# Sliding-window score unit on VectorE: both masked copies ahead of both row maxima, with the maxima in PSUM

### What does this kernel compute?

```python
s = jnp.einsum('bnqkgd,bnjkd->bkgnqj', qb, kb).astype(jnp.float32) * (hd ** -0.5)
diff = W + qi - kj                       # W = 128, keys: previous block and own block
win = (diff >= 0) & (diff < W)
s = jnp.where(mask[None, None, None], s, -jnp.inf)
m = jnp.maximum(jnp.max(s, -1, keepdims=True), sink)
p = jnp.exp(s - m)
p = p / (jnp.sum(p, -1, keepdims=True) + jnp.exp(sink - m))
o = jnp.einsum('bkgnqj,bnjkd->bnqkgd', p.astype(v.dtype), vb)
```

### What was edited?

In a score unit, VectorE now issues the two masked copies back to back, then the two row maxima. The maxima go into four columns of the second bank's previous-block half, whose scores have been used by then, in place of the SBUF tile `mrow`; `negm` reads them from there. The first maximum waits for both copies. The bank numbers of TensorE's units are moved into a table; their values stay.

```diff
-        mrow = creg.put("mrow", [128, 16])
...
                 cs = kslot(t)
+                views = [banks[bank_of[("sc", t, u, g)]][:, :].rearrange("p (i s k) -> p i s k", i=2, s=2) for g in range(2)]
+                rowmax = views[1][:, 0, 1 - cs, 0:4].rearrange("p (g i) -> p g i", g=2)
                 for g in range(2):
-                    view = banks[bank_of[("sc", t, u, g)]][:, :].rearrange("p (i s k) -> p i s k", i=2, s=2)
-                    cur, prev = view[:, :, cs, :], view[:, :, 1 - cs, :]
+                    cur, prev = views[g][:, :, cs, :], views[g][:, :, 1 - cs, :]
                     done(ve.copy_predicated(out=cur, mask=pmask.bitcast(I32).unsqueeze(1).to_broadcast([128, 2, 128]), data=prev), v_cp, t, u, g)
-                    after(v_cp, t, u, g)
-                    if t == 1:
+                if t == 1:
+                    for g in range(2):
+                        cur = views[g][:, :, cs, :]
+                        after(v_cp, t, u, g)
                         done(ve.tensor_tensor(out=cur, in0=cur, in1=mbias[:, :].unsqueeze(1).to_broadcast([128, 2, 128]), op=ALU.add), v_cp, t, u, g, "b")
-                        after(v_cp, t, u, g, "b")
-                    done(ve.tensor_reduce(out=mrow[:, 8 * g + 2 * u:8 * g + 2 * u + 2], in_=cur, axis=mybir.AxisListType.X, op=ALU.max), v_cp, t, u, g, "m")
+                for g in range(2):
+                    after(v_cp, t, u, *((g, "b") if t == 1 else (g,)))
+                    if g == 0:
+                        after(v_cp, t, u, 1)
+                    done(ve.tensor_reduce(out=rowmax[:, g, :], in_=views[g][:, :, cs, :], axis=mybir.AxisListType.X, op=ALU.max), v_cp, t, u, g, "m")
                 after(v_cp, t, u, 1, "m")
...
-                done(ve.scalar_tensor_tensor(out=heads(negm), in0=heads(mrow), scalar=-SSCALE, in1=heads(nsink), op0=ALU.mult, op1=ALU.min), v_m, t, u)
+                done(ve.scalar_tensor_tensor(out=heads(negm), in0=rowmax, scalar=-SSCALE, in1=heads(nsink), op0=ALU.mult, op1=ALU.min), v_m, t, u)
                 if u == 3:
                     after(v_m, t, u)
                     if t:
                         after(v_den, t - 1, 2)
                     done(ve.tensor_tensor(out=esum[:, :], in0=negm[:, :], in1=sink2[:, :], op=ALU.add), v_m, t, "e")
```

More of the change, by code:

```diff
@@ L137 @@
 POOL_STEP = [("kv", "s", 0), ("ga", "t", 1), ("zl", "s", 0), ("ln1", "w", 0), ("ln", "n", 0), ("qb", "s", 1), ("D", "s", 0), ("y", "t", 0)]
+BANK = {"kv": 0, "lra": 0, "z": 0, "Lc": 0, "pt0": 0, "pt1": 4, "kT": 0, "kqT": 6, "A": 7, "U": 4, "o": 6, "sc0": 4, "sc1": 6, "sc2": 4, "sc3": 4,
+        "pv0": 6, "pv1": 5, "pv2": 7, "qT": 6, "y": 4, "xT": 6}
 LAST, PREV, UP0 = NSUB - 1, NSUB - 2, 11
@@ L446, in build @@
             (PE_STEP, PE_JOIN), (ACT_STEP, ACT_JOIN), (DVE_STEP, DVE_JOIN), (POOL_STEP, POOL_JOIN)))
-        PE_MIX, ACT_MIX, DVE_MIX, POOL_MIX = PE_MIX + PE_TURN + FFN, ACT_MIX + ACT_TURN + FFN, DVE_MIX + DVE_TURN + FFN, POOL_MIX + POOL_TURN + FFN
+        PE_MIX, ACT_MIX, DVE_MIX, POOL_MIX = (mix + turn + FFN for mix, turn in (
+            (PE_MIX, PE_TURN), (ACT_MIX, ACT_TURN), (DVE_MIX, DVE_TURN), (POOL_MIX, POOL_TURN)))
         norms = [("p",) + (g * 4 + s,) for name, g, s in DVE_RUN if name == "ln"] + [("ln", 0)] + [(name, i) for name, i, a in DVE_MIX if name in ("ln", "ln1")]
@@ L817, in xT @@
                 for half in range(2):
-                    bkb = take(6 + half, ("xT", n, half), *((a_hT, n) if half == 0 else (v_hT, n)))[:, :].bitcast(BF16)
+                    bkb = take(BANK["xT"] + half, ("xT", n, half), *((a_hT, n) if half == 0 else (v_hT, n)))[:, :].bitcast(BF16)
                     for c in range(4):
@@ L837, in lra @@
             def lra(s, a):
-                bkb = take(0, ("lra", s), a_lra, s)[:, :].bitcast(BF16)
+                bkb = take(BANK["lra"], ("lra", s), a_lra, s)[:, :].bitcast(BF16)
                 te.wait_ge(v_lo.sem, v_lo.of(s))
@@ L844, in kv @@
                 te.wait_ge(v_hT.sem, v_hT.of(s))
-                proj(("kv", s), s, w_sm[:, :, :], v_ropek, s, ring=0)
+                proj(("kv", s), s, w_sm[:, :, :], v_ropek, s, ring=BANK["kv"])
             def z(s, a):
-                bk = take(0, ("z", s), v_ls, s)
+                bk = take(BANK["z"], ("z", s), v_ls, s)
                 te.wait_ge(a_lra.sem, a_lra.of(s))
@@ L887, in D_ @@
                 done(te.matmul(bk[:, :], lhsT=tri[:, :], rhs=zl[:, :], start=False, stop=True), p_mix, "D", s, 0)
-                bk = take(0, ("Lc", s), v_ein, s)
+                bk = take(BANK["Lc"], ("Lc", s), v_ein, s)
                 for h in range(4):
@@ L894, in kqT_ @@
             def kqT_(t, a):
-                bkb = take(6, ("kqT", t), a_kqT, t)[:, :].bitcast(BF16)
+                bkb = take(BANK["kqT"], ("kqT", t), a_kqT, t)[:, :].bitcast(BF16)
                 te.wait_ge(v_km.sem, v_km.of(t))
@@ L902, in A_ @@
             def A_(t, a):
-                bk = take(7, ("A", t), v_AT, t)
+                bk = take(BANK["A"], ("A", t), v_AT, t)
                 te.wait_ge(a_kqT.sem, a_kqT.of(t))
@@ L911, in U_ @@
                 for i in range(2):
-                    bk = take(4 + i, ("U", t, i), v_U, t, 2 * i + 1)
+                    bk = take(BANK["U"] + i, ("U", t, i), v_U, t, 2 * i + 1)
                     for h in (2 * i, 2 * i + 1):
@@ L921, in o_ @@
                 for i in range(2):
-                    bk = take(6 + i, ("o", t, i), v_ya, t, 2 * i + 1)
+                    bk = take(BANK["o"] + i, ("o", t, i), v_ya, t, 2 * i + 1)
                     for h in (2 * i, 2 * i + 1):
@@ L929, in sc @@
             def sc(t, u):
-                bks = [take((6 if u == 1 else 4) + g, ("sc", t, u, g), a_P, t, u) for g in range(2)]
+                bks = [take(BANK["sc%d" % u] + g, ("sc", t, u, g), a_P, t, u) for g in range(2)]
                 if u == 0:
@@ L941, in pt @@
             def pt(t, i):
-                bkb = take(4 if i or t == LAST else 0, ("pt", t, i), v_PT, t, i)[:, :].bitcast(BF16)
+                bkb = take(BANK["pt%d" % i] if t < LAST else 4, ("pt", t, i), v_PT, t, i)[:, :].bitcast(BF16)
                 te.wait_ge(a_P.sem, a_P.of(t, 2 * i + 1))
@@ L950, in pv @@
                 te.wait_ge(v_PT.sem, v_PT.of(t, i))
-                own = take(6 - i, ("pv", t, i), v_tb, t, i)
+                own = take(BANK["pv%d" % i], ("pv", t, i), v_tb, t, i)
                 if i == 0:
-                    take(7, ("pv", t, 2), v_tb, t, 2)
+                    take(BANK["pv2"], ("pv", t, 2), v_tb, t, 2)
                 shared = banks[bank_of[("pv", t, 2)]]
@@ L964, in swaT @@
                 if s >= 0:
-                    bkb = take(6, ("qT", s), a_qT, s)[:, :].bitcast(BF16)
+                    bkb = take(BANK["qT"], ("qT", s), a_qT, s)[:, :].bitcast(BF16)
                     te.wait_ge(g_qtm.sem, g_qtm.of(s))
@@ L970, in swaT @@
                     done(m, p_mix, "qT", s)
-                bkb = take(0, ("kT", s), a_kT, s)[:, :].bitcast(BF16)
+                bkb = take(BANK["kT"], ("kT", s), a_kT, s)[:, :].bitcast(BF16)
                 te.wait_ge(g_ktm.sem, g_ktm.of(s))
@@ L975, in y @@
             def y(t, a):
-                bkb = take(4, ("y", t), a_yT, t)[:, :].bitcast(BF16)
+                bkb = take(BANK["y"], ("y", t), a_yT, t)[:, :].bitcast(BF16)
                 te.wait_ge(g_y.sem, g_y.of(t))
```

### What did one profiled run look like?

The page is one execution under the profiler, slowest core; times in us unless marked ns, Lnnn a source line. Parts: engine busy times, 40 slices in busy tenths (PEclk is TensorE's granted clock), DMA queues, the critical chain, the costliest instruction groups (busy, mean ns, idle before and its releaser), DMA issues.

```text
span 2571.2 us, 50801 instructions; the slowest of 8 cores (2559.7 to 2571.2 us)
## 1 busy us (share of the span) xinstructions
PE 2313.6 (90%) x14222; PEld 1127.8 (44%) x14222; DVE 1945.1 (76%) x3889; ACT 1548.3 (60%) x3353; POOL 1160.6 (45%) x1572
## 2 busy tenths in 40 slices
PE   1888888988988889888888887899999999999998
PEld 1333344444444444444444443444444444444443
DVE  4567757787787787787777776788787878787786
ACT  1666556666666666666666666555564646455562
POOL 1222053444543544444444443455555555545554
PEclk9799989999999999999999998899999999999999
DMA  9998132434521221210000005442112111202111
GB/s 166 181 167 162 42 91 40 73 59 65 79 42 34 50 49 27 50 42 18 34 34 22 30 34 163 127 126 72 58 50 69 39 66 34 82 26 74 42 42 50
DMA packets 75881, 174.49 MB, mean 68 GB/s; under 512 B 7500, under 2 KB 44748, under 8 KB 74920
## 3 DMA queue, kind: packets, MB, share of 16 engines
q1 hardware_dynamic: 48616, 128.21, 15.2%
q0 software_dynamic: 26992, 43.03, 13.4%
HBM read 180.14 MB, written 51.40 MB: 90 GB/s over the span
## 4 chain that ended last, share of the span: by engine, by line
PE 61%; ACT 13%; DVE 11%; issue 9%; DMA 3%; POOL 1%; DVEq 1%; ACTq 0%; another core or an unknown queue 0%; SPq 0%; POOLq 0%
PE bank L1028 23%; PE bank L830 14%; PE bank L1040 11%; ACT E L1061 3%; ACT P L1061 3%; DMA w_ga<-w_ada 2%; DVE U L1659 2%; DVE negm L1635 2%; DVE mrow L1629 1%; ACT L1061 1%; PE bank L945 1%; PE bank L753 1%; PE bank L771 1%; DVE bank L1624 1%; ACT sq L1061 1%
## 5 line engine op out<-in xcount | busy, mean ns | idle before, releaser
L1028 PE MATMUL bank<-h2T,w_up 128*128 128x512 bf16 x2816 | 614.6, 381 | 3.2 <-DVE h2T L1788 1.3
L1028 PEld LDWEIGHTS bank<-h2T,w_up 128*128 128x128 bf16 x2816 | 275.8, 98 | 338.5 <-issue 11.1
L1040 PE MATMUL bank<-w_down_sb,fbuf 128*128 128x512 bf16 x1408 | 307.6, 379 | 0.1
L1827 DVE SCALAR_TENSOR_TENSOR acc<-bank,cw,acc 128x510 f32<-128x510 f32 x352 | 263.3, 748 | 37.7 <-DVE acc L1824 1.4
L1061 ACT ACTIVATE acc<-bank,cb,cw 128x512 f32<-128x512 f32 x352 | 273.1, 778 | 30.2 <-POOL fbuf L2077 29.7
L1824 DVE SCALAR_TENSOR_TENSOR acc<-bank,cw,acc 128x511 f32<-128x511 f32 x352 | 261.2, 742 | 33.1 <-ACT acc L1061 24.9
L2077 POOL TENSOR_TENSOR fbuf<-acc,acc 128x512 bf16<-128x512 f32 x176 | 223.9, 1272 | 25.2 <-ACT acc L1061 22.1
L1040 PEld LDWEIGHTS bank<-w_down_sb,fbuf 128*128 128x128 bf16 x1408 | 136.8, 98 | 161.5 <-issue 0.6
L1061 ACT ACTIVATE halo<-bank 128x2 f32<-128x2 f32 x352 | 60.0, 171 | 205.5 <-PE bank L1028 204.1
L2088 POOL TENSOR_TENSOR acc<-acc,edge 128x2 f32<-128x2 f32 x352 | 69.7, 198 | 239.5 <-DVE acc L1827 210.2
L1929 POOL TENSOR_TENSOR rn<-mv,small 128x1 f32<-128x1 f32 x162 | 38.5, 238 | 250.4 <-DVE mv L1492 249.9
(11 more groups left out here) (267 smaller groups left out, 5007.6 us busy)
## 6 DMA issues: line engine op xcount, KB each, us to landing
xr<-x_main SPq DMA_DIRECT2D x33, 512.0 KB, 5.9
s_x<-xr SPq DMA_DIRECT2D x33, 512.0 KB, 4.3
xa<-s_x SPq DMA_DIRECT2D x33, 512.0 KB, 3.6
xb<-s_x SPq DMA_DIRECT2D x32, 512.0 KB, 3.4
xr<-x_pre SPq DMA_DIRECT2D x31, 512.0 KB, 8.3
out<-xb SPq DMA_DIRECT2D x30, 512.0 KB, 2.6
s_up<-w_up POOLq DMA_DIRECT2D x8, 1408.0 KB, 18.2
w_up<-s_up SPq DMA_DIRECT2D x11, 1024.0 KB, 14.4
```

Of the source, the lines that this page charges most:

```text
L1028: m = te.matmul(bk[:, :], lhsT=w_up[c // 4][:, kc, (c % 4) * 128:(c % 4 + 1) * 128], rhs=h2T[:, kc, :], start=(kc == 0), stop=(kc == KC - 1))
L1040: m = te.matmul(bk[:, :], lhsT=fbuf[:, kk, s * 128:(s + 1) * 128], rhs=w_down[:, kk, half * 512:(half + 1) * 512], start=(kk == 0), stop=( ...
L1827: done(ve.scalar_tensor_tensor(out=a[:, 2:512], in0=bk[:, 0:510], scalar=cw[:, 0, c:c + 1], in1=a[:, 2:512], op0=ALU.mult, op1=ALU.add), v ...
```

### How fast was the old version?

| what | value |
|---|---|
| median of 3 runs | 2573.22 us (2571.99 to 2815.39) |
| profiled execution: its own time, span | 2572.78 us, 2571.2 us |
| spans of the 8 cores | 2559.7 to 2571.2 us |
| busy over the span: PE, DVE, ACT, POOL | 90%, 76%, 60%, 45% |
| chain that ended last: PE, ACT, DVE, issue | 61%, 13%, 11%, 9% |
| of it, `negm` (L1635), `mrow` (L1629), masked copies (L1624) | 2%, 2%, 1% |
| masked copies L1624 | 264, mean 419 ns |
| row maxima L1629 | 264, mean 425 ns, idle before them 28.3 us in all |
| three mixer steps (1190 to 1304 us), busy per 38 us: PE, DVE, ACT, POOL | 33.9, 29.2, 25.8, 17.1 us |

### What did the forecast say?

In mixer steps TensorE, busy 33.9 of 38 us, was taken to lose the rest to waits on a chain through VectorE and ScalarE. 29 us (unit 0) plus 6 us (reordering) made 2573 - 35 = 2538 us, between 2505 and 2562.

### Faster or slower?

The kernel now needs 1.7% less time.

The undisturbed runs of the changed kernel took 2527.2 to 2529.2 us, against 2572.0 to 2573.3 us before: the ratio is 0.9827, with a 95% interval of 0.9805 to 0.9849, so 44.5 us or 1.7% less. The median of all four timed runs, 2685.29 us, is not used: in two of them one die ran at a granted clock of 0.81 and took 2.84 ms.

A forecast was written before the change was run, and what follows sets the result against it.

The forecast's parts named there:

- Unit 0: Mixer steps, unit 0: negm comes 0.7 + 0.2 us earlier, all 0.9 us counted; 29 us over 32 steps.
- Units 1 to 3: Mixer steps: only the reordering counted, about 0.2 us a step, 6 us; unit 3's esum probably inherits the stall.
- The step that failed: Unit 3: TensorE gets transposes sooner but waits as long for the values multiplication; VectorE's list still resumes at 1222.0.
- The case without a stall on esum: Unit 3: if esum does not stall, another 1.2 us a step come back, about 2500 us; chance one in five.
- What I expected of the reordering alone: Maxima in SBUF: negm's mean rises to about 0.85-0.9 us, mixer step stays 38.0 us, kernel 2567 to 2575 us.
- The way to end slower: Maxima or negm 0.5 us slower in 132 units, stall moves on whole: about 2640 us; over 2% slower 0.03.

### Why was the prediction right in its result, and where a step failed?

**The main cause.** The gain comes from `negm`, the four-column instruction that makes the exponential's bias. Before, both its sources lay in SBUF, and when it started under a large GpSimd instruction on SBUF it lasted until that one ended: 0.88 us under `RA` in score unit 0 and mostly 2.2 us under `xr` in unit 3, 84 us in all over what 132 times 0.166 us would be. With one source in PSUM it takes 0.163 us always. This move alone, in the old order, gave 35 us of the 44.5 us that the whole change gave. The new order added about 10 us, 6 of them in unit 0, where `negm` starts 0.2 us sooner. That GpSimd's instruction is what is waited for was shown on `negm` itself: with the new order alone and both sources in SBUF, it took 0.16 to 0.17 us in the 26 steps where it started just ahead of `xr`'s second instruction, and 1.9 to 2.2 us in the five where it started after it. It was also shown on `esum`, the sum after unit 3's `negm` with both sources in SBUF: with `xr`'s second instruction cut from 1024 to 64 columns it fell from 1.91 to 0.19 us, and the kernel to 2498 us. The Trainium skill, "SBUF — State Buffer", section "Who interferes with whom", says that a VectorE instruction with two SBUF inputs contends with a GpSimd instruction that reads SBUF, and that one with at most one SBUF input, outside the two-port modes, does not. The Trainium skill, "SBUF — State Buffer", section "Summary: rules for kernel authors", adds that the second of such a pair to issue is blocked until the first finishes. This trace agrees where VectorE comes second: 0.163 us with one source in PSUM under the same `RA`, 0.88 us with two in SBUF. Where VectorE comes first, no run here shows GpSimd held: `xr`'s second instruction took 2.35 us where `negm` came first and 2.34 us where it came later.

**The direction and the size.** Forecast were 35 us less (2538 us), measured 44.5 us less (about 2528.7 us). The forecast had two terms, and the steps can be read against each: 0.9 us a step for the short `negm` of unit 0, and 0.2 us a step for the reordering in the units 1 to 3.

**Unit 0: 0.9 us a step, right in size, partly wrong in the wait.** From the first copy to ScalarE's start took 2.93 us before and 2.02 us after. The 0.91 us went nearly whole into the end: taking the maxima back to SBUF in the changed kernel, which brings back unit 0's stall and in five steps unit 3's, cost about 29 us, and 0.91 x 32 is 29. I saw it come back through ScalarE's exponentials, VectorE's `U` and TensorE's wait for `U`. That wait gave only 0.21 us a step (14.3 to 12.2 us in ten steps). The larger part came off a wait that I had not named: TensorE waited 0.56 us a step for `AT`, a result of VectorE for the linear attention that stands behind unit 0's `negm` in VectorE's list, and no longer does.

**Units 1 to 3: mis-sized, and not for the reason I gave.** I took 0.2 us a step there, for the reordering. The stall did pass from `negm` to `esum` as forecast (178 to 1906 ns), but what I missed is that this exchange is itself worth time. `ein`, VectorE's next instruction, used to start 0.43 us after `xr` ended, behind a gap of 0.17 us and `esum`; now `esum` and the gap lie inside the stall, and `ein` starts as `xr` ends (0.05 us before the recorded end). So `ll` and all that waits for it came 0.48 us a step earlier against `xr`. From the first copy to ScalarE's `ecol` took 22.02 us before and 20.60 us after: of the 1.42 us, unit 0 explains 0.91 and this exchange 0.48. The mean of 29 steps fell by the same 1.42 us (38.14 to 36.72 us), which is 41 us; the rest of the 44.5 us lies in the first steps and in what stands around the 29 and is not taken apart here. The reordering in the units 1 to 3 was worth nothing: in the units 1 and 2 it was hidden, since ScalarE comes to their `P` only behind a wait of 2.8 to 2.9 us for TensorE, in both kernels, and in unit 3 a stall's end does not come earlier because its start does.

**The step that failed.** I wrote that in unit 3 TensorE gets its transposes sooner and then waits as long for the multiplication by the values, because VectorE's list goes on no earlier than before. That reason was wrong. VectorE's list did go on earlier, by 0.48 us against `xr`. `negm` was ready 2 us earlier, but in ScalarE's list `ecol` stands ahead of unit 3's `P`, and `ecol` needs `ll`, which VectorE makes behind `esum`. ScalarE still waited 1.3 us a step there, and `P` began 0.11 us after `ecol`, as before. So the transposes came sooner by what `ll` gained and no more: TensorE's wait for `P` fell from 1.33 to 0.76 us a step, and a wait ahead of the multiplication stands in neither list. What was left of the stall was held against `P`. My conclusion for unit 3, no more than the small term, was too low by this half microsecond a step.

**The case without a stall on esum.** I put it at about 2500 us, 1.2 us a step. Without `esum` on VectorE the kernel took 2501 us, which is 0.87 us a step below the measured 2528.7. That the absolute time was met is luck: the 1.2 us were too much by about what the terms before had been too little.

**What I expected of the reordering alone was wrong too.** I expected it to be worth nothing; with the new order and the maxima in SBUF the kernel took 16 us less. This was not its 0.2 us a unit: being 0.2 us earlier, `negm` got into the 0.14 us gap between GpSimd's two `xr` instructions in 26 of 31 steps, and the stall passed to `esum`, just as the move to PSUM makes it do. Those steps are mostly 37.5 us long, and the ones where it came too late mostly 38.0 us, as before the change. Hence the sum of the two parts taken alone (16 + 35 us) is more than both together.

**The way to end slower** was that reading and writing four columns in the bank in use costs 0.5 us a unit. It costs 8 to 9 ns a maximum (425 to 433 ns in the old order, 419 to 428 ns in the new), and `negm` with its source in PSUM takes 0.163 us.

What stays open: with the maxima in PSUM alone the kernel gained 35 us where I had worked out 39. The traced execution took 2536.3 us, and its 29 steps were 1.15 us shorter on average, 37 us over 32 steps, and not 1.2. Two others took 2540 and 2541 us; without a trace of them nothing shows where.

### What carries over to other kernels?

When a tiny instruction has a mean far over its median, look at what another engine is doing as it ends, and not at the instruction: if it ends with the other's, price the stall by what stands behind its end, not by its length. Moving one source to PSUM freed that one instruction here, but the next one with two SBUF sources took over the rest of the wait; look for it before you count. And read each waiting engine's own list before saying what an earlier result releases.

### What did the runs show of the hardware?

Not expected: how fine the timing is on which a stall turns. A VectorE instruction that came 0.2 us earlier started in a gap of 0.14 us between two GpSimd instructions, in 26 of 31 steps, and 13 us of the kernel hung on it. Then, the stall is recorded as the blocked instruction's own busy time (2.2 us for four columns) and not as idle time. It appears in no list of what VectorE waits for, only as the waits of others (ScalarE's for `ll`, TensorE's for `P` and `AT`), and it makes VectorE look busier than its work is: of the 42 us that its busy time fell with the change (1945.1 to 1903.5 us), 27 are stall (84 us off `negm`, 57 us onto `esum`).
